# A two-layer decoder trunk on one core: row tile 0 opens the first block, the gate blocks stand between the scan's steps, expert 0 gets a list of its own, and fewer units are split before the last expert

**Trace summary.** How to read it: one execution, slowest core, us unless ns; L and a number is a source line. 1 busy time by engine, 2 the same in 40 slices (tenths; PEclk the granted TensorE clock), 3 DMA queues, 4 the chain that set the end, 5 groups by cost and what they waited for, 6 DMA issues and landing times.

```text
span 1459.8 us, 16636 instructions
## 1 busy us (share of the span) xinstructions
PE 1330.2 (91%) x5957; PEld 1070.2 (73%) x5957; DVE 909.5 (62%) x958; ACT 767.1 (53%) x859; POOL 240.6 (16%) x188
## 2 busy tenths in 40 slices
PE   6999988969999999859999999996999999987866
PEld 4778757857888888647888888885788888864355
DVE  5361334477899998746424744447799999981054
ACT  5542212446777777635535422234677778771144
POOL 0000000021243334130000000002123343321020
PEclk9999989979999999979999999998999999997978
DMA  7222201328999999841431312233799999994431
GB/s 305 87 87 85 88 15 35 141 87 318 371 380 382 384 381 381 303 178 65 152 115 59 144 58 102 88 123 108 273 387 389 375 382 366 374 360 186 174 116 58
DMA packets 53739, 308.84 MB, mean 212 GB/s; under 512 B 10696, under 2 KB 10896, under 8 KB 21168
## 3 DMA queue, kind: packets, MB, share of 16 engines
q1 hardware_dynamic: 36864, 260.13, 46.9%
q0 software_dynamic: 15088, 35.34, 6.8%
q10 hardware_dynamic: 1728, 12.58, 2.1%
HBM read 302.77 MB, written 24.12 MB: 224 GB/s over the span
## 4 chain that ended last, share of the span: by engine, by line
PE 83%; DVE 6%; ACT 4%; DMA 3%; issue 2%; ACTq 0%; POOL 0%; SPq 0%; DVEq 0%; POOLq 0%
PE bank L254 24%; PE bank L255 23%; PE bank L256 23%; PE bank L740 2%; PE bank L414 2%; PE bank L669 2%; DMA raw<-in_weight_stream 1%; PE bank L537 1%; PE bank L752 1%; PE bank L793 1%; DVE WL L321 1%; PE bank L703 1%; DMA Y<-y 1%; PE bank L529 1%; ACT WX L949 1%
## 5 line engine op out<-in xcount | busy, mean ns | idle before, releaser
L321 DVE TENSOR_TENSOR WL<-raw,WH 128x2048 fp32r<-128x2048 f32 x218 | 495.1, 2288 | 137.8 <-ACT WH L309 137.0
L254 PE MATMUL bank<-WH,XTH 128*128 128x512 f32 x1216 | 488.1, 401 | 13.7 <-DVE XTL L1505 7.9
L309 ACT ACTIVATE WH<-raw 128x2048 fp32r<-128x2048 f32 x218 | 416.6, 1917 | 159.4 <-DMA raw<-in_weight_stream 96.2
L255 PE MATMUL bank<-WL,XTH 128*128 128x512 f32 x1216 | 478.7, 394 | 0.0
L256 PE MATMUL bank<-WH,XTL 128*128 128x512 f32 x1216 | 478.4, 393 | 0.0
L254 PEld LDWEIGHTS bank<-WH,XTH 128*128 128x128 f32 x1216 | 231.6, 191 | 61.8 <-DVE XTL L1505 8.7
L256 PEld LDWEIGHTS bank<-WH,XTL 128*128 128x128 f32 x1216 | 231.1, 190 | 49.7
L255 PEld LDWEIGHTS bank<-WL,XTH 128*128 128x128 f32 x1216 | 231.6, 190 | 46.6
L325 DVE SCALAR_TENSOR_TENSOR WL<-raw,gain_cols,WH 128x512 fp32r<-128x512 f32 x96 | 65.0, 747 | 86.0 <-ACT WH L315 86.0
L254 PE MATMUL bank<-WH,ATH 128*128 128x512 f32 x256 | 105.9, 414 | 12.4 <-DVE ATL L1533 12.4
L255 PE MATMUL bank<-WL,ATH 128*128 128x512 f32 x256 | 103.2, 403 | 0.0
(11 more groups left out here) (235 smaller groups left out, 1315.1 us busy)
## 6 DMA issues: line engine op xcount, KB each, us to landing
raw<-in_weight_stream SPq DMA_DIRECT2D x242, 1024.0 KB, 7.2
WX<-in_weight_stream ACTq DMA_DIRECT2D x8, 1024.0 KB, 7.7
Y<-y POOLq DMA_DIRECT2D x12, 512.0 KB, 6.0
hn<-HN POOLq DMA_DIRECT2D x8, 512.0 KB, 2.9
WOV<-in_weight_stream ACTq DMA_DIRECT2D x4, 1024.0 KB, 12.0
H<-in_x SPq DMA_DIRECT2D x4, 512.0 KB, 6.8
gain<-in_gains POOLq DMA_DIRECT2D x4, 512.0 KB, 3.6
WOV<-y POOLq DMA_DIRECT2D x4, 512.0 KB, 8.2
```

What stands on the lines that cost most here:

```text
L254: pe.matmul(dst, ah, bh, start=start, stop=False)
L255: pe.matmul(dst, ah, bl, start=False, stop=False)
L309: last = self.eng.activation(WH[:, ss, :], raw[:, rs, :], ACT.Copy)
L321: last = self.eng.tensor_tensor(WL[:, rs, :], raw[:, rs, :], WH[:, ss, :], ALU.subtract)
```

**Starting point.**

| what | us |
|---|---|
| median of three runs | 1452.52 |
| profiled execution | 1461.62 |
| its span, first to last instruction | 1459.8 |
| PE busy | 1330.2 (91%) |
| DVE busy | 909.5 (62%) |
| ACT busy | 767.1 (53%) |
| POOL busy | 240.6 (16%) |
| mean granted TensorE clock | 0.950 |

**Computes.**

```python
def gla_mixer(h, w_in, w_gate_up, b_gate, g_head, w_out):
    z = h @ w_in
    q, k, v, r, a = jnp.split(z, ...)
    ...
    attn = jnp.where(causal, jnp.einsum('bhnik,bhnjk->bhnij', q_dec, k_dec), 0.0)
    o_intra = jnp.einsum('bhnij,bhnjv->bhniv', attn, v)
    chunk_kv = jnp.einsum('bhnjk,bhnjv->bhnkv', k_end, v)
    def step(state, inp):
        decay, kv = inp
        return decay[..., None] * state + kv, state
    _, states = lax.scan(step, s0, ...)          # 8 chunks of 64 tokens
    o = o_intra + jnp.einsum('bhnik,bhnkv->bhniv', q_dec, states)
    o = rms_norm(o, g_head)                      # per head
    o = jax.nn.silu(r) * o
    return o @ w_out

def hier_moe(h, w_rg, b_rg, w_re, b_re, w_gate, w_up, w_down):
    # best of 4 groups, then the best 2 of its 4 experts, softmax weights
    ...
    act = jax.nn.silu(a) * b * cb[:, :, None]    # a, b: h times w_gate, w_up of each expert
    return jnp.einsum('sef,efd->sd', act, w_down)

# per layer: h = h + mixer(rms_norm(h)); h = h + hier_moe(rms_norm(h)); h = h + (p @ w_up) * sigmoid(rms_norm(h) @ w_gate)
# at the end: rms_norm(h, final_norm_g)
```

**Change tried.**

1. **Start.** The identity is loaded by itself and units 0 and 1 stand between the x tiles on SP's queue. PE multiplies V0 tile by tile as the row tiles are transposed (tiles 0 to 2, each next transpose in the middle of a tile), then the decay rank, then V0's tile 3.
2. **Scan.** The eight tiles of R0 and R1 are no longer blocks of their own: `gate_tile(i)` puts one after the masked product and one at the end of every scan step. They use banks 0 and 1, scores bank 2, the outputs banks 3 and 4, kv banks 5 and 6. The keys are transposed inside V1. The gain of the head norm is multiplied in by half tiles; for R1 ACT leaves silu(r) in PSUM and DVE multiplies from there.
3. **Router.** The splits of UP's next unit stand earlier; the transposed low half of tile 3 goes ahead of the norm; all four `up(0)` tiles go before the ranks.
4. **Expert 0's list.** From the ranks of column 0 alone DVE makes a 128x512 selection, PE four matmuls of 2 columns, and DVE writes `gather_col` itself; the full table is finished inside step 0 of the experts, behind the first gather's low half. `token_weights` and `list_extra` move to the end of step 0.
5. **Last expert.** The look-ahead in the last steps stops at unit PG-1; units PG and PG+1 are split at the head of `ple`, PG+2 and PG+3 together later.
6. **End.** The roots of tiles 0 and 1 are taken together, tile 2's after tile 3's gate, and the final norms go in pairs.
7. POOL's first gain load goes ahead of the gain rows.

Its core:

```diff
             load_x(0)
+            sp.dma_start(ident, consts_in[:, C_ID:C_ID + P]).then_inc(S["ident_loaded"], 16)
             sp.dma_start(gain[:, :], gains_in[0]).then_inc(S["first_gain_loaded"], 16)
+            load_unit(0)
             load_x(1)
-            sp.dma_start(con[:, :], consts_in).then_inc(S["constants_loaded"], 16)
+            load_unit(1)
             load_x(2)
             load_x(3)
             sp.dma_start(rwa[:, :, :], wa_in).then_inc(S["wa_loaded"], 16)
-            for u in range(RAW):
-                sp.dma_start(raw[:, u, :], weight_stream[u]).then_inc(raw_loaded[u], 16)
+            sp.dma_start(con[:, P:C_END], consts_in[:, P:C_END]).then_inc(S["constants_loaded"], 16)
+            load_unit(2)
+            load_unit(3)
             sp.dma_start(small[:, :], small_in).then_inc(S["misc_loaded"], 16)
             sp.dma_start(scan_mask[:, :], scan_in).then_inc(S["misc_loaded"], 16)
             sp.dma_start(WGU[:, :], wgu_in).then_inc(S["misc_loaded"], 16)
+            load_unit(4)
+            load_unit(5)
...
-                step(i, i, (lambda j, i=i: split.to(unit_of(layer, i, j) + AHEAD)) if split else None)
+                step(i, i, (lambda j, i=i: split.to(min(unit_of(layer, i, j) + AHEAD, PG[layer] - 1))) if split else None)
...
+            def transpose_first(t):
                 pe.wait_ge(S["rows_ready"], t + 1)
                 transpose_tile(0, t, normed)
+
+            pe.wait_ge(S["ident_loaded"], 16)
+            transpose_first(0)
+            for t in range(NT - 1):
+                block_tile(V0, 0, t, lambda: transpose_first(t + 1))
             pe.wait_ge(S["xt_lo"], 8)
             pe.wait_ge(S["wa_lo"], 1)
             for k in range(KD):
                 last = mm3(pe, ps[4][:, :], WAH[:, k, :], WAL[:, k, :], XTH[:, k, :], XTL[:, k, :],
                            k == 0, k == KD - 1)
             last.then_inc(S["a_done"], 1)
-            block_of_tiles(V0, 0, lambda t: None)
+            block_tile(V0, 0, NT - 1)
...
+            def gate_tile(i):
+
+                if i >= 2:
+                    if i < 6:
+                        wait_freed(pe, "r0", i - 2)
+                    else:
+                        pe.wait_ge(S["r_gated"], i - 5)
+                else:
+                    wait_freed(pe, "v1", NT - 1)
+                block_tile(R0 if i < NT else R1, 0, i % NT, bank=ps[i % 2])
...
+            wait_freed(pe, "v1", NT - 1)
             for t in range(NT):
                 kv(2 * t)
                 pe.wait_ge(S["mask_done"], t + 1)
-                if t >= 2:
-                    pe.wait_ge(S["o_gated"], t - 1)
+                if t:
+                    pe.wait_ge(S["o_gated"], t)
                 for h in range(HEADS):
 
                     pe.matmul(o_bank(t, h), AS[:, t % 2, h, :], VG[:, t, h * HV:(h + 1) * HV], start=h % 2 == 0,
                               stop=False, skip_group_check=True)
+                gate_tile(2 * t)
                 kv(2 * t + 1)
                 if t:
                     inter(2 * t).then_inc(S["inter_done"], 1)
+
+                pe.wait_ge(S["state_ready"], 2 * t + 1)
+                inter(2 * t + 1).then_inc(S["o_done"], 1)
                 if t + 1 < NT:
                     scores(t + 1)
-
-                pe.wait_ge(S["state_ready"], 2 * t + 1)
-                inter(2 * t + 1).then_inc(S["o_done"], 1)
+                gate_tile(2 * t + 1)
...
+                up(0, range(NT))
+
+                pe.wait_ge(S["mask16_ready"], layer + 1)
+                pe.wait_ge(S["counting_ready"], 1)
+                ones_r, before_r = counting[:, 0, :], counting[:, 1, :]
+                M = mask16
+                for t in range(NT):
+
+                    for b in range(t):
+                        pe.matmul(ps[7][:, t * 16:(t + 1) * 16], ones_r, M[:, b, :], start=b == 0, stop=False)
+                    last = pe.matmul(ps[7][:, t * 16:(t + 1) * 16], before_r, M[:, t, :], start=t == 0, stop=True)
+                last.then_inc(S["rank_done"], 1)
+
+                pe.wait_ge(S["select_ready"], layer + 1)
+                for t in range(NT):
+                    last = pe.matmul(ps[6][:, 320:322], select_first[:, t, :], token_rows[:, t, :],
+                                     start=t == 0, stop=t == NT - 1)
+                last.then_inc(S["first_formed"], 1)
+                for t in range(NT):
+                    last = pe.matmul(ps[7][:, 64:80], ones_r, M[:, t, :], start=t == 0, stop=t == NT - 1)
+                last.then_inc(S["counted"], 1)
...
+            first_root(0)
+            first_root(1)
+            split.to(0)
+            high(0, 0)
+            split.to(1)
+            high(0, 1)
+            first_root(2)
+            first_root(3)
+            high(0, 2)
             act.wait_ge(S["wa_loaded"], 16)
             act.activation(WAH[:, :, :], rwa[:, :, :], ACT.Copy).then_inc(S["wa_hi"], 1)
-            split.to(1)
-
-
-            act.wait_ge(S["a_done"], 1)
-            act.activation(aT[:, :], ps[4][:, :], ACT.Copy).then_inc(S["a_copied"], 1)
+            high(0, 3)
+            split.to(V0 + AHEAD)
...
+            def gate_out(i):
+
+                if i < NT:
+                    tile_out("r0", R0, i, lambda j, bank: act.activation(
+                        SR[:, j, 0:512], ps[i % 2][:, :], ACT.Silu))
+                else:
+                    tile_out("r1", R1, i - NT, lambda j, bank: act.activation(
+                        ps[i % 2][:, :], ps[i % 2][:, :], ACT.Silu))
+
+            split.to(R0 + AHEAD)
+            act.wait_ge(S["gain_cols_ready"], 1)
             for t in range(NT):
-                act.activation(KT[:, t, :], ps[4 + t][:, :], ACT.Copy).then_inc(S["kt_copied"], 1)
-            warm_sqrt()
-            for t in range(NT):
-
+                gate_out(2 * t)
+                if t == 2:
+                    split.to(R1 + AHEAD)
                 act.wait_ge(S["o_done"], t + 1)
                 if t:
                     act.wait_ge(S["o_gated"], t)
-                ob = 2 if t % 2 == 0 else 6
                 for h in range(HEADS):
-                    src = ps[ob + h // 2][:, (h % 2) * HV:(h % 2 + 1) * HV]
-                    link(act.activation(o_junk[:, :], src, ACT.Square, accum_out=oss[:, 0, h:h + 1]))
+                    src = ps[3 + h // 2][:, (h % 2) * HV:(h % 2 + 1) * HV]
+                    link(act.activation(ps[7][:, 0:HV], src, ACT.Square, accum_out=oss[:, 0, h:h + 1]))
                 act.activation(oss[:, 1, :], oss[:, 0, :], ACT.Sqrt, bias=EPS, scale=1.0 / HV).then_inc(S["o_root"], 1)
+                gate_out(2 * t + 1)
...
+                split.to(PG[layer] + 1)
                 warm_sqrt()
...
+                    if layer and t == NT - 1:
+                        warm_sqrt()
+                        tile_root(m + 1, t - 1)
                     act.wait_ge(S["ple_added"], 8 * layer + 4 + t + 1)
                     square(m + 1, t, junk3[:, :])
-                    if layer:
+                    if layer == 0 and t < NT - 1:
+                        high(n + 1, t)
+                    if layer and t == 1:
+                        tile_root(m + 1, 0)
+                        tile_root(m + 1, 1)
+                    if layer and t == NT - 1:
                         tile_root(m + 1, t)
...
+            def gate(i):
+
+                t = i % NT
+                if i < NT:
+                    wait_freed(dve, "r0", t)
+                    dve.tensor_tensor(SR[:, t, 0:512], SR[:, t, 0:512], gain[:, 0:512], ALU.mult)\
+                        .then_inc(S["sr_scaled"], 1)
+                else:
+                    wait_freed(dve, "r1", t)
+                    dve.tensor_tensor(SR[:, t, 512:D], ps[i % 2][:, :], SR[:, t, 512:D], ALU.mult)\
+                        .then_inc(S["r_gated"], 1)
...
+            for t in range(NT):
+                state(2 * t)
+                if t == 0:
+                    split.to(R0 + AHEAD)
+                gate(2 * t)
+                state(2 * t + 1)
+                if t == 2:
+                    split.to(R1 + AHEAD)
+                if t + 1 < NT:
+                    mask(t + 1)
+                gate_o(t)
+                gate(2 * t + 1)
...
+                    if t == NT - 1:
+                        low(n, t)
+                        split.to(UP[layer] + 1)
...
+                dve.wait_ge(S["mask16_ready"], layer + 1)
+                link(dve.tensor_scalar(off_first, mask16[:, :, 0], -1.0, float(2 * SEQ), ALU.add, ALU.mult))
+
+
+                dve.wait_ge(S["rank_done"], layer + 1)
+                rank_all = ps[7][:, 0:64].rearrange("p (t e) -> p t e", t=NT)
+                link(dve.tensor_tensor(rank_first, rank_all[:, :, 0], off_first, ALU.add))
+                spread = [P, NT, P]
+                dve.tensor_tensor(select_first, iota.unsqueeze(1).broadcast_to(spread),
+                                  rank_first.unsqueeze(2).broadcast_to(spread), ALU.is_equal)\
+                    .then_inc(S["select_ready"], 1)
```

(13 more changed lines are left out.)

270 lines of the change are left out of this document (130 added, 140 removed).

**Effect.** Change in run time: -3.5%.

| | before | changed |
|---|---|---|
| median of the timed runs, us | 1451.43 (4 runs, 1449.96 to 1452.80) | 1402.33 (4 runs, 1400.91 to 1404.94) |
| ratio, 95% interval | | 0.9652, 0.9628 to 0.9676 |
| profiled execution, us | 1461.62 | 1401.43 |

The kernel is 49.1 us faster. The forecast was 1388: the direction held, and so did the wide range of 1375 to 1405, but the result lies outside the 1378 to 1396 that the forecast's own chance of 0.62 covered, and the gain was put 15 us too high. The profiled pair differs by 60.2.

The account below looks back on a forecast made before the run. PE was taken as the bound inside the experts, with its idle time and lower clock between blocks to be won. Terms 2.5 + 17.5 + 21 + 9 + 11.5 + 3 = 64.5 off 1452.5 gave 1388 us; range 1375 to 1405.

Parts of the forecast that it names:

- The base of the sum: Whole kernel: the profiled 1461.6 was 9.1 over the median, so the gains were taken from the median, 1452.5.
- 1, start: Start of the kernel: PE's first 512-column matmul comes 5.6 us earlier, 2.5 us won, bounds 1 lost to 4 won.
- 2, scan: Scan with its gate tiles up to GO0: PE no longer waits inside, 17.5 us won, bounds 7 and 20.
- Both scan rivals: Scan: late gate chain makes PE wait, 1398 us, chance 0.12; or interleaved scan stays at 1.2 GHz, 1466, chance 0.02.
- 3, router: Router of either layer: the short list brings the first gather and expert forward, 10.5 us won each, bounds 5 and 13.
- 4, last expert: Last expert: down starts sooner without PG splits; 9 us in layer 0 (5 to 10), 11.5 in layer 1 (7 to 14).
- 5, end: End of the kernel: last matmul to last norm's end takes 5.4 us instead of 8.5, 3 won, bounds 1 and 4.
- the router gives half: Routers: stores and gather, or DVE's late list, leave each router winning only 5 us, time 1399, chance 0.17.

Follow-up runs that it names:

- second profile of before: The kernel before, with no edit, run again for another profile of it: measured 1454.73 us.
- second profile: The changed kernel, with no further edit, run again beside the kernel before: 1402.48 us, ratio 0.965; its profiled execution took 1404.37 us.

**Why the prediction was right and wrong.**

**The base of the sum: the largest miss.** "The profiled execution took 1461.6, 9.1 over the median; I take the same from the median." The step that failed is the second half of this sentence. The 9 us were no fixed surcharge: the second profile of before lacks 6.9 of them, 4.9 in the scan and 1.4 in the start, both time at 1.2 GHz. The scan's share is time that the change takes away, so it was counted once in the terms (17.5 was read at a clock of 0.81) and once more through the median. The changed kernel's profiled execution stood 0.9 under its own median. Of the 14.3 us between forecast and result, 9.1 + 0.9 = 10.0 are this step; the other 4.3 are the terms, 64.5 against the 60.2 of the profiled pair. They are small only because misses cancel in them: against that pair the last experts gave 6.7 less than forecast and the routers, with the experts of layer 1, 3.1 less, while the scan gave 4.5 and GO0 and GO1 1.3 more. Against the ordinary execution of before the terms came to 53.3, so they were 11.2 too large together, 7.2 of it in the last experts and 3.1 in the routers.

**1, start: right.** First 512-column matmul at 16.62 (16.7 forecast); 1.5 to 2.9 won for 2.5.

**2, scan: right in mechanism, right in size by luck.** 82.8 us from V1's end to GO0 (86 forecast), no wait for `o_gated`, clock 1.00, 3.1 from the last gate tile to GO0 (3.3). The sum of the groups was 3 us too high: two `inter` groups in a row take 2.9, not 2 x 1.94. The gain is 17.1 against an ordinary execution, and 22.0 against the one profiled first. That the forecast of 17.5 meets the 17.1 is luck: the base was read 4.9 too long, and the plan for the scan was 4.5 too long. Both scan rivals fell: two more loads a step still fit the margin.

**3, router: the size nearly right, the chain wrong.** 9.1 and 10.2 (7.4 and 9.5 in the second profile), less 1.4 in the experts of layer 1, for 10.5 each. The first expert came 29.0 us behind the last block, not 25.6. The step that failed is "so the row store sets the gather", and with it that the gather sets the expert. The store was on time, 16 us behind the block; the short list was ready at 17.4 instead of 15.8, because DVE waited 2.5 us for ranks that PE counts behind its up block:

```profile
272.30 0.16 DVE L1520 TENSOR_TENSOR first<-bank,first 128x4 f32<-128x4 f32 x1 [2.50 <-PE bank L677]
275.19 1.08 POOL L1822 DMA_INDIRECT XG<-hn,gather_col  x1 [3.22 <-DVE gather_col L1528]
```

The gather then landed 4.4 us behind the start of its issue, at 279.6, and PE came to it at 282.4 only: its up block and the logits ran at 0.81 of the clock, with a wait of 1.05 in the middle. Filling that wait in both layers gave 6 us, though the two waits are 2.1. The wait for a unit in the second expert (1.3 forecast) came in layer 1 alone, at 1.1, and in neither layer of the second profile.

**4, last expert: the term that was mis-sized.** 5.0 and 8.8 (6.2 and 6.1 in the second profile) for 9 and 11.5. The transposes-to-down part came nearly as forecast (2.1 and 1.5 us for 1.5), and POOL's column 10.4 us behind the transposes (8.75 forecast, 17.8 before). "What follows is DMA and combine, and unchanged" was wrong: an earlier scatter meets the unit transfers, 5.9 us instead of 3.2. In layer 1 the same happened to the scatter of expert 14 and to the extra gather, beside nine megabytes of weights; I had it as a bound (7) and not in the value. PE entered the rounds' first matmul 5.9 us sooner instead of 10.2. The other 2.9 are shorter rounds, 1.2 in the first and 1.7 in the second, where more matmuls ran at 2.4 GHz; in the second profile of the changed kernel the rounds gave only 0.3, so the 1.3 that the prediction added for them is not borne out.

**5, end: right.** 5.4 us from the last matmul (1390.8) to the last norm's end (1396.2), 2.5 to 2.7 won for 3.

The rivals did not come true: "the router gives half" had 1399, close to the result, but the routers gave 7.4 to 10.2 of their 10.5.

**What to carry to other kernels.**

Before a gain is read from one profiled execution, ask what in it ran at the lower clock: time lost there differs from one execution to the next, and it must not be subtracted both as a term and as an offset. Waits of 1 us between small matmuls, in stretches at a granted clock near 0.8, were here worth 2.7 us and more each, so fill such a wait with any tile that is ready. When an edit brings an indirect DMA forward, look at what the DMA engines carry at its new time, and look at who is queued behind the engine that issues.
